# Two key pages of the first sequence get an early load and a home in the states' buffer

## The edit

`states` is 1,536 columns wide, which is two pages of 768. The first sequence's pages 4 and 5 are loaded there, issued right behind the projection's last weights, with a semaphore of their own. Their pads are cleared and filled there too. The four-slot ring then has no load for these two pages, so the second sequence's pages 0 and 1 go into the slots that pages 0 and 1 of the first have left. On GpSimd the sums of block 2 are copied before the value loads begin, and the first two value pages are loaded together. The late value pages use the semaphores of the other value pages.

```diff
--- before.py
+++ after.py
@@ -317,6 +317,8 @@
         b = [sb(f"b{i}", [128, 3 * NT]) for i in range(5)]
         end_keys_t = sb("end_keys_t", [128, 3, 384])
         states = sb("states", [128, 3, DB, 64])
+        early_pages = states[:, :, :, :].rearrange("p j b e -> p (j b e)").rearrange("p (n c) -> p n c", n=2)
+        EARLY = (4, 5)
         new_row_all = sb("new_row_all", [ROWS, DB, NS])
         gate_bias = sb("gate_bias", [ROWS, NBLK + 1])
         gate_sums = sb("gate_sums", [64, 4, NBLK])
@@ -415,7 +417,7 @@
         y_turned, y_copied_act, y_copied_dve, f_out = sem("y_turned"), sem("y_copied_act"), sem("y_copied_dve"), sem("y_out")
         first_squares_ready, first_squares_added = sem("first_squares_ready"), sem("first_squares_added")
         out_tok, out_keys, out_st = sem("out_tok"), sem("out_keys"), sem("out_state")
-        late_v_in = [sem(f"late_v_in{j}") for j in range(LATE)]
+        early_k_in = sem("early_k_in")
         squares_ready, squares_added = sem("squares_ready"), sem("squares_added")
 
         block = ctx.enter_context(nc.Block())
@@ -502,18 +504,24 @@
                 kmv = a["cache_moba_k"].rearrange("l n p h d -> p (l n) (h d)")
                 kfv = a["cache_fox_k"].rearrange("l n p h d -> p (l n) (h d)")
 
+                def load_page(q, pg, to, landed):
+
+                    page = sp.value_load(pages[0:1, q * NPG + pg:q * NPG + pg + 1], min_val=0, max_val=NPOOL - 1)
+                    sp.dma_start(to[:, 0:AW], kmv[:, ds(page + L * NPOOL, 1), :].rearrange("p a c -> p (a c)")).then_inc(landed, 16)
+                    sp.dma_start(to[:, AW:AW + BW], kfv[:, ds(page + L * NPOOL, 1), :].rearrange("p a c -> p (a c)")).then_inc(landed, 16)
+
                 def key_page(q, pg):
 
                     Q, s = L * DB + q, pg % 4
                     if q == 0 and pg < 4:
                         for w in range(2):
                             sp.wait_ge(split_done[w], L * USES + OFF["wout"] + 1)
+                    elif q == 1 and pg < 2:
+                        sp.wait_ge(keys_turned, 3 * (L * BLOCKS) + 2 + pg)
                     else:
                         block, a_ = divmod(Q * NPG + pg - 4, 2)
                         sp.wait_ge(keys_turned, 3 * block + 2 + a_)
-                    page = sp.value_load(pages[0:1, q * NPG + pg:q * NPG + pg + 1], min_val=0, max_val=NPOOL - 1)
-                    sp.dma_start(key_pages[:, s, 0:AW], kmv[:, ds(page + L * NPOOL, 1), :].rearrange("p a c -> p (a c)")).then_inc(k_in[s], 16)
-                    sp.dma_start(key_pages[:, s, AW:AW + BW], kfv[:, ds(page + L * NPOOL, 1), :].rearrange("p a c -> p (a c)")).then_inc(k_in[s], 16)
+                    load_page(q, pg, key_pages[:, s, :], k_in[s])
 
                 def store_tokens(groups, stored):
 
@@ -532,6 +540,10 @@
                                      a["state_hgrn"][ds(L, 1), :, hs:hs + 2, :, :].rearrange("l b h d e -> (l h d) b e")
                                      ).then_inc(states_in, 16)
 
+                if L:
+                    sp.wait_ge(out_st, L * 96)
+                for n, pg in enumerate(EARLY):
+                    load_page(0, pg, early_pages[:, n, :], early_k_in)
                 sp.wait_ge(forget_copied, L + 1)
                 sp.wait_ge(rows_copied_dve, L * 8 + 3)
                 sp.wait_ge(rows_copied_act, L * 7 + 3)
@@ -541,7 +553,8 @@
                 sp.dma_start(outs["fox_logf_sample"].rearrange("l b t h -> l (b t) h")[ds(L, 1), :, :].rearrange("l t h -> (l t) h"),
                              tokf[0:NS, 2, :]).then_inc(out_keys, 16)
                 for pg in range(NPG):
-                    key_page(0, pg)
+                    if pg not in EARLY:
+                        key_page(0, pg)
                 for q in range(1, DB):
                     for pg in range(NPG):
                         key_page(q, pg)
@@ -606,12 +619,13 @@
                 def add_past(i):
 
                     q, n = divmod(i, NBLK)
-                    if i < 2:
+                    if i < 3:
                         pool.wait_ge(pads_cleared, L + 1)
                     else:
                         pool.wait_ge(keys_turned, 3 * (L * BLOCKS + i - 1))
                     pg = 2 * (n % 2)
-                    pool.tensor_copy(key_pages[:, pg:pg + 2, AW + BW:AW + BW + BH], past_of[:, L, q, 2 * n:2 * n + 2, :]).then_inc(past_in, 1)
+                    to = early_pages if i == 2 else key_pages[:, pg:pg + 2, :]
+                    pool.tensor_copy(to[:, :, AW + BW:AW + BW + BH], past_of[:, L, q, 2 * n:2 * n + 2, :]).then_inc(past_in, 1)
 
                 def load_page(q, pg, to, landed):
 
@@ -629,13 +643,13 @@
 
                     pool.wait_ge(prompt_scores_ready, (L + 1) * NH)
                     for pg in range(first, first + count):
-                        load_page(DB - 1, pg, late_pages[:, pg, :], late_v_in[pg])
-
-                add_past(0)
-                add_past(1)
+                        load_page(DB - 1, pg, late_pages[:, pg, :], v_in[pg])
+
+                for i in range(3):
+                    add_past(i)
                 pool.wait_ge(win_used, L * (WIN_TILES + 1) + WIN_TILES + 5)
                 settle(pool)
-                for i, first, count in ((2, 0, 1), (3, 1, 1), (4, 2, 2), (5, 4, 2)):
+                for i, first, count in ((3, 0, 2), (4, 2, 2), (5, 4, 2)):
                     load_values(0, first, count)
                     add_past(i)
                 load_values(0, 6, 2)
@@ -1334,6 +1348,9 @@
                         c = t // 2 + 2
                         lo(c % 2, L * USES + OFF["win"] + c // 2, 8, 256 if c < WIN_CHUNKS - 1 else 128)
                     if t == 23:
+                        if L:
+                            dve.wait_ge(out_st, L * 96)
+                        link(dve.memset(early_pages[:, :, AW + BW:], 0.0))
                         link(dve.memset(key_pages[:, :, AW + BW:], 0.0))
                         give(pads_cleared)
                 give(win_used)
@@ -1902,11 +1919,15 @@
                     for j in range(4):
                         a_, pr = divmod(4 * u + j, 6)
                         pg = 2 * n + a_
-                        if j == 0 or pr == 0:
-                            te.wait_ge(k_in[pg % 4], ((L * DB + q) * 2 + pg // 4) * 32 + 32)
+                        early = q == 0 and pg in EARLY
+                        if (j == 0 or pr == 0) and early:
+                            te.wait_ge(early_k_in, (L + 1) * 64)
+                        elif j == 0 or pr == 0:
+                            skipped = L + 1 if q or pg > EARLY[-1] else L
+                            te.wait_ge(k_in[pg % 4], ((L * DB + q) * 2 + pg // 4 + 1 - (skipped if pg % 4 < 2 else 0)) * 32)
                         if u == 0 and j == 0:
                             te.wait_ge(past_in, L * BLOCKS + i + 1)
-                        last = te.transpose(PS[:, bank, 128 * j:128 * j + 128], key_pages[:, pg % 4, 128 * pr:128 * pr + 128], ident)
+                        last = te.transpose(PS[:, bank, 128 * j:128 * j + 128], (early_pages[:, pg - EARLY[0], :] if early else key_pages[:, pg % 4, :])[:, 128 * pr:128 * pr + 128], ident)
                     last.then_inc(keys_turned, 1)
 
                 turn_rows(12)
@@ -1955,10 +1976,8 @@
                     for pg in range(NPG):
                         late = q == DB - 1 and pg < LATE
                         page = (late_pages if late else value_pages)[:, pg, :]
-                        if late:
-                            te.wait_ge(late_v_in[pg], (L + 1) * 32)
-                        else:
-                            te.wait_ge(v_in[pg], (L * (DB - 1 if pg < LATE else DB) + q + 1) * 32)
+                        loads = min(q + 2, DB) if pg < LATE and q >= DB - 3 else q + 1
+                        te.wait_ge(v_in[pg], (L * DB + loads) * 32)
                         for g, c in enumerate(GROUP_PAIR):
                             te.matmul(PS[groups[g], bank, 0:128], weight_cols[:, pg, groups[g]], page[:, c:c + 128], start=pg == 0, stop=False, skip_group_check=True)
                         for g, (c, to) in enumerate(GROUP_REST):
```

## The program it belongs to

```
for l in range(2):
    x = x + 0.5 * swiglu(rmsnorm(x))                     # D 1024, FF 2816
    qa,ka,va, qf,kf,vf, ff, qc,fc,ic,gc = rmsnorm(x) @ w_in
    oa = moba(rope(qa), [pages_k | rope(ka)], [pages_v | va])   # 6 heads, blocks of 256 keys, best 3
    of = fox(qf, [pages_k | kf], [pages_v | vf], logf)          # 5 heads, forgetting bias
    oc, s_new = hgrn2(qc, fc, ic, state)                        # 5 heads, state 64 x 64 per head
    x = x + [oa | of | oc] @ w_out
    x = x + 0.5 * swiglu(rmsnorm(x))
y = rmsnorm(x)
```

## Where the time went without the edit

| what | before |
|---|---|
| median of 3 runs | 1699.12 us (1692.98 to 1700.55) |
| profiled execution, its own time | 1700.69 us |
| its span | 1699.0 us |
| granted TensorE clock, mean | 0.97 |
| TensorE busy with matmuls | 1612.7 us (95%) |
| VectorE, ScalarE, GpSimd busy | 1053.1, 674.4, 162.4 us |
| key turns (line 1909) | 115.4 us busy, 28.6 us idle just before them |

### Profiler output for the unedited kernel

One profiled execution on the slowest core, in us unless ns is written; L12 is line 12 of the kernel. 1 busy time (PEld: TensorE's weight loads), 2 busy tenths in 40 slices (PEclk: granted clock), 3 DMA queues, 4 the chain that ended last, 5 costly groups with the idle time before them and its releaser, 6 DMA issues. The chain is left out here.

```text
span 1699.0 us, 35356 instructions
## 1 busy us (share of the span) xinstructions
PE 1612.7 (95%) x13333; PEld 1498.6 (88%) x13333; DVE 1053.1 (62%) x1784; ACT 674.4 (40%) x987; POOL 162.4 (10%) x329
## 2 busy tenths in 40 slices
PE   6999999999989699999999999999999888999998
PEld 5999999986667599999999999999666667999997
DVE  6666557756586566665566665666647755766654
ACT  4333333446444553333343333325545443433322
POOL 0000000013335100000000000000233340000000
PEclk9999999999999899999999999999989998999999
DMA  6444446447767444444444444564767783544444
GB/s 199 151 148 148 142 155 146 127 151 246 227 219 248 147 149 149 148 148 136 161 149 148 148 142 152 152 149 115 236 201 231 222 258 99 175 148 148 142 149 136
DMA packets 282235, 282.34 MB, mean 166 GB/s; under 512 B 43022, under 2 KB 271046, under 8 KB 281990
## 3 DMA queue, kind: packets, MB, share of 16 engines
q1 hardware_dynamic: 266338, 234.28, 44.3%
q0 software_dynamic: 14464, 46.48, 8.5%
q10 hardware_dynamic: 1316, 0.03, 0.1%
HBM read 274.34 MB, written 6.40 MB: 165 GB/s over the span
## 5 line engine op out<-in xcount | busy, mean ns | idle before, releaser
L1692 PE MATMUL PS<-xh,whi 128*128 128x320 f32 x1840 | 576.4, 313 | 14.2 <-DVE xl L999 8.2
L1692 PE MATMUL PS<-xl,whi 128*128 128x320 f32 x1840 | 569.7, 310 | 0.0
L1692 PE MATMUL PS<-xh,wlo 128*128 128x320 f32 x1840 | 569.6, 310 | 0.0
L665 ACT ACTIVATE whi<-raw 128x2048 fp32r<-128x2048 f32 (+1 forms) x181 | 330.9, 1829 | 567.2 <-PE PS L1692 561.4
L990 DVE TENSOR_TENSOR wlo<-raw,whi 128x2048 fp32r<-128x2048 f32 (+1 forms) x181 | 395.1, 2184 | 237.8 <-ACT whi L665 236.3
L1692 PEld LDWEIGHTS PS<-xh,whi 128*128 128x128 f32 x1840 | 346.3, 188 | 17.4 <-DVE wlo L990 11.3
L1692 PEld LDWEIGHTS PS<-xh,wlo 128*128 128x128 f32 x1840 | 346.3, 188 | 1.5
L1692 PEld LDWEIGHTS PS<-xl,whi 128*128 128x128 f32 x1840 | 346.1, 188 | 0.0
L1692 PE MATMUL PS<-hh,whi 128*128 128x320 f32 x704 | 217.8, 309 | 0.0
L1692 PE MATMUL PS<-hl,whi 128*128 128x320 f32 x704 | 217.7, 309 | 0.0
L1692 PE MATMUL PS<-hh,wlo 128*128 128x320 f32 x704 | 217.6, 309 | 0.0
(11 more groups left out here) (271 smaller groups left out, 1815.3 us busy)
## 6 DMA issues: line engine op xcount, KB each, us to landing
raw<-in_ffn_w_gate SPq DMA_DIRECT2D x45, 1024.0 KB
raw<-in_ffn_w_up SPq DMA_DIRECT2D x45, 1024.0 KB
raw<-in_ffn_w_down SPq DMA_DIRECT2D x32, 1024.0 KB
key_pages<-in_cache_moba_k SPq DMA_DIRECT2D x128, 192.0 KB, 3.0
raw<-in_w_in SPq DMA_DIRECT2D x46, 512.0 KB
value_pages<-in_cache_moba_v POOLq DMA_DIRECT2D x118, 192.0 KB, 3.4
key_pages<-in_cache_fox_k SPq DMA_DIRECT2D x128, 160.0 KB, 3.8
value_pages<-in_cache_fox_v POOLq DMA_DIRECT2D x118, 160.0 KB, 4.1
```

Of the source, the lines that this page charges most:

```text
L665: act.activation(whi[s][:, 0:nk, 0:w], raw[s][:, 0:nk, 0:w], ACT.Copy).then_inc(hi_done[s], 1)
L1692: last = te.matmul(out, w[wslot][r, kt, cols], x[r, at, :], start=start and n == 0 and m == 0, stop=stop and n == len(ktiles) - 1 and m == 2)
```

## Timing with the edit

Change in run time: +0.51%.

The changed kernel takes 1709.63 us (median of 20 runs, 1698.06 to 1717.73) against 1699.61 us for the one before, measured in the same rounds (20 runs, 1686.53 to 1706.36). The ratio is 1.0051, with a 95% interval of 1.0036 to 1.0067. It is slower, by about 0.5%. The mean granted TensorE clock of the profiled run is 0.963, against 0.97.

The account below looks back on a forecast made before the run. TensorE was taken to set the pace, busy 95% of the span. About 2.5 us of waiting and 1.5 to 2.5 us of slow clock per layer, put at 8 to 9 us in all, gave 1690.5 us, range 1683 to 1699 us.

Parts of the forecast that it names:

- nothing behind the first stage gives the gain back: After the start of the cached-key attention: the 8 to 9 us gain stays, since TensorE is busy 95% of the span.
- The strongest way to a loss: Cached keys' start: wait moves to block 3, clock falls as before, paired value pages delay pages 6 and 7; about 1701 us.
- 8 to 9 us for all this: Start of the cached-key attention, both layers: total removed, from less waiting and less slow clock.
- 2.5 us of waiting: First sequence's third block: about 2.5 us of TensorE's wait removed in each layer, where it idled 2.84 and 2.12 us.
- 1.5 to 2.5 us of slow clock: Behind the third block's wait: this much removed per layer, of up to 5 and 3.4 us lost at half speed.
- 1 to 2 us of wait that it expected to come back: At block 3: a rest of the wait returns, as TensorE gets there some 3 us sooner.

## Afterwards

### Why the forecast gain came out as a loss

**The main cause.** The change gave the late value pages, which only the last sequence reads, the semaphores of the ordinary value pages. On these the late pages are counted before the load of the seventh sequence. So the values of the sixth sequence wait for pages they don't need, which GpSimd issues just before TensorE gets there. In the profiled runs that stretch, from the scores of block 26 to those of block 27 (of a layer's 32 blocks of cached keys, counted from 0), grew from 10.7 to 20.5 us in the first layer and from 12.1 to 19.9 us in the second. With this part alone, in the kernel before, the time is 1716.68 us against 1700.34 us (ratio 1.0097, interval 1.0072 to 1.0122). With the late pages on a semaphore of their own and all the rest of the change kept, it is 1693.27 us (ratio 0.9969, interval 0.9946 to 0.9991). The loss of about 16 us and the gain of about 7 us make the measured loss of 0.5%.

**The step that failed.** The forecast of 1690.5 us held that nothing behind the first stage gives the gain back, since TensorE is busy 95% of the span. That step took the diff to be the early load alone. The semaphores and wait counts of the late value pages were in the diff as well, and no term of the sum stood for them. The busy share couldn't show it, because it describes the old waits. The new wait had to be read from the counts: the sixth sequence needs six loads of a slot, and the changed code waits for seven. The trace of the kernel before even had the time of the seventh. There GpSimd issued the late pages from 531.5 us to 539.7 us, with a median of 4.7 us from issue to landing, while the sixth sequence's value matmuls ran from 538.2 to 541.4 us. By that median the last page lands at about 539.7 + 4.7 = 544.4 us (an estimate), six microseconds after these matmuls began. In the profiled run of the changed kernel the last page was there 6.4 us after they could have begun.

**The forecast of the other side also missed it.** The strongest way to a loss was said to be a wait that moves to the fourth block, with 1701 us. In the profiled run of the changed kernel that was small: 0.69 us for the fourth block and 1.83 us in the two after it in the first layer, at a granted clock of 1.00, and 0.71 and 1.75 us in the second, with 0.85 in the 10 us behind. With three of the five late pages on shared semaphores (1703.54 us) the second layer did show it, 2.61 us at the fourth block with the clock at 0.83. It can't be the loss, since it lies ahead of block 26, where the changed kernel gained.

**What was right, and what was luck.** The waits for the first sequence's third block, its fifth and sixth key page (2.84 and 2.12 us), are gone. In the first layer the low clock behind them is gone too: from 370 to 390 us it is granted at 1.00, where it was 0.75 and 0.74, and the fourth block's twelve key turns take 0.87 + 0.88 us, where they took 2.82. The forecast counted 8 to 9 us for all this. The profiled run of the changed kernel shows 5.2 and 4.2 us gained between block 0 and block 26, and the timed runs with the late pages apart show 7.1 us by the medians, with an interval of 1.5 to 9.2 us. So the size of that term was about right.

Its parts were not. The forecast took 2.5 us of waiting off each layer, and 1.5 to 2.5 us of slow clock. (These add up to 8 to 10 us, and the 1 to 2 us of wait that it expected to come back are not taken off.) Most of the wait came back: over the first 50 us of the cached keys TensorE's waits for key pages went from 3.3 us to 2.5 us in each layer, 0.8 us less. The clock gave more than was counted. From block 0 to block 26 it went from 0.92 to 0.95 in both layers, which is up to some 5 us each (an estimate: 167 us x 0.08 less 161 us x 0.05). That the two errors cancel was luck.

**How a wait of 4 us costs 9.8.** In the first layer the idle time that ends with the landing of a late page adds up to 3.95 us. Around these gaps the value matmuls come in short pieces, and from 537.4 us they run at the lower of the two levels of the granted clock, 1.2 GHz. It is 0.50 in all of 540 to 550 us. The state sums that follow took 5.29 us instead of 3.25, and the prompt's state 1.60 instead of 0.97. By the starts in the two timelines the 9.8 us are 3.95 us idle, some 1.3 us because the first four pages' matmuls come in pieces, and some 4.5 us of lower clock from the fifth page on. The other engines hardly worked meanwhile: in these 10 us VectorE was busy for 0.48 us and ScalarE not at all. The Trainium skill, page "TensorE: Matmul & The Clock Gate", Part 1, names these two states of the clock gate and says that it goes by how busy the engine has recently been. The trace agrees: the same 96 state sums run at both speeds, the slower ones behind the gap.

**Why the wait is for seven loads.** The late page is issued before the sixth sequence's values are used, and the seventh sequence's page only after. So a count of seven loads means that all six and the late page are there, while a count of six could be reached with the late page's share before the sixth page is complete. The Trainium skill, page "DMA: Bandwidth & Descriptors", section "Why a DMA increments its semaphore by 16 and not by 1", advises one semaphore for each slot in flight, not one for each stream, because a later transfer's completions can fill the count of an earlier one. No run here tried the lower count. What the runs do show is the other price of sharing, time: the waiter must take the larger count.

**Left open.** In the profiled pair another 3.3 us lie outside the stages with cached keys. The timed ratios of the two parts multiply to 1.0066 and the change measures 1.0051 (1.0036 to 1.0067), so no third cause is needed. Why those stretches differ was not tried. The gain of 7 us is that of the early pages together with the other part of the change, that the first two value pages are loaded in one go. The two were not run apart.

### What to carry to other kernels

Read every changed semaphore and every changed wait count in a diff as a change of its own, and ask what the waiter now waits for that it didn't before. When two streams share one semaphore, the one that reads early has to wait for whatever the other has issued ahead of its next load. Before two streams are merged, compare in the trace the landing of the one with the first use of the other. If a semaphore must be saved, join those whose waiter can take the full count at no cost: here, with one semaphore for all five late pages, no matmul of the last sequence waited for one, since it begins to read them 42 us after the last is issued.

### What the runs showed of the hardware

The lower clock can double the price of a wait that comes in pieces. With three of the late pages on shared semaphores (1703.54 us) there were idle gaps of 0.21, 0.95 and 0.71 us in the first layer, and the granted clock was 1.00 from 530 to 540 us and 0.83 in the next 10. With all five, the gaps were 0.48, 0.92, 0.60, 0.57 and 1.38 us, and it was 0.85 and then 0.50. In the kernel before, without any gap for a late page, it was 1.00 and 0.83. The line between the two is not sharp: in the second layer the gaps for the three pages, 1.22, 0.40 and 1.70 us, came with 0.85 in the window from 1360 to 1370, and with the late pages on a semaphore of their own (1693.27 us) the clock was 0.89 from 530 to 540, where the state sums wait 0.90 us in their middle.
